# Difference attention's tail in a two-model chain: the order of its last steps and where the out-projection's third and fourth slots are split

## The chip, the cores and the metric

The kernel runs on one core of a Trainium2 chip. The metric is the device time of one execution in microseconds, as the median of several. A core has five engines that matter here: TensorE (PE, matmuls and transposes; PEld are its weight loads), VectorE (DVE), ScalarE (ACT), GpSimd (POOL), and SyncE (SP), which issues the transfers.

## The reference, cut to what matters

Two networks of two layers each are run one after the other on 512 tokens of width 1024. The change lies in the mixer of the second network, which comes once in each of its layers:

```python
def second_block(x, ...):
    h = x
    for l in range(DEPTH):                      # DEPTH = 2
        u = rms_norm_2(h, norm1_g[l])
        proj = u @ w_in[l]
        ...
        y_diff = diff_attention(dq, dk, dv, ...)
        ...
        mix = jnp.concatenate([y_pool, y_diff, y_gla], axis=-1)
        h = h + mix @ w_out[l]
        z = rms_norm_2(h, norm2_g[l])
        h = h + jnp.square(jax.nn.relu(z @ w_mlp1[l])) @ w_mlp2[l]
    return rms_norm_2(h, final_norm_g)
```

`diff_attention` has four heads. Each head takes two softmax maps over the same keys, subtracts lambda times the second from the first, multiplies the result by the values and normalises each head's 128 channels by their root mean square. `mix` has 1024 channels, so `mix @ w_out` has eight tiles of 128 to contract over: tiles 0 and 1 come from the pooling mixer, 2 to 5 from the four attention heads, 6 and 7 from the gated linear attention.

## The kernel before, in words

**Products in three terms.** Every large product is made of 128x128 weight tiles times 128x512 activations. Each operand is held as a rounded part (`hi`) and a rest (`lo`), and each tile product takes three matmuls: w_hi x hi, w_hi x lo, w_lo x hi.

**The ring (class `Ring`, L497).** Weights come in slots of 128 x 8 x 256 elements (1 MB): two 128-column output tiles with all eight contraction tiles. SP loads slot i into one of two raw buffers (`load`, L538, with the transfer on L543) as soon as slot i-1's `lo` is taken (`lo_ready`). ACT rounds it (`round_hi`, L545, on L551) and DVE takes the rest (`take_lo`, L564, on L570; or in quarters with `take_lo_part`, L554, on L559). There are three split buffers, so slot i is rounded only once slot i-3 has been used up (`slot_done`). A stage splits the slots of the next one ahead: `AHEAD` = 2.

**The stage of attention (`attention_2`, L3021).** One loop counter n runs on every engine: for n = 0 to 15 a step is one block of 128 queries of one head (head n // 4, with 4, 3, 2, 1 blocks of keys). PE makes the scores (L3091), DVE the maxima, ACT the exponentials (L3219), DVE combines the two maps into one (L3285). Two steps later PE transposes the combined map block by block (`turn`, L3119), ACT copies the result to SBUF (L3231), and one step later still PE multiplies by the values (`values`, L3130). When a head's four blocks are done, ACT squares its output (L3239), PE sums the squares over the channels with a matmul by ones (L3179, "o" in `uses`), ACT makes the inverse root (L3206, L3208), DVE scales the head's tile (L3298, `normed`), ACT rounds it (L3249, for the last tile L3253) and DVE takes its rest (`rest`, L3262). `READY` = (0, 1, 6, 7, 2, 3, 4, 5) is the order in which the eight tiles become ready; tile 5 is the last head.

From n = 16 on, the stage also begins the out-projection, for its slots 0 and 1 (96 matmuls), which are split beside the attention. The order on PE before is written out at L3180 to L3196: the first five ready tiles' w_hi x hi of slot 0 (n = 16), their w_hi x lo (n = 17), then the same of slot 1 (n = 18, 19), then the first five tiles' w_lo x hi and the next two tiles' three terms for both slots, and last tile 5's three terms for both. So both slots are complete only at the end. `turn(15)` and `values(14)` come behind the first ten of these matmuls and `values(15)` behind the second ten. On ACT, slot 2 is rounded at n = 18, ahead of the last head's squares (n = 19).

**The stage of the out-projection (`products`, L811, called through `add_projected` and `project`).** It has four slots, 0 to 3, with two of the eight output tiles each. Slots 0 and 1 are begun in attention (`begun`); PE has 2 x 48 matmuls left. DVE adds each pair of tiles to x as its slot is done (`Follow.store`, L706, with the update on L2087), ACT rounds the new x times the next norm's gain (L733) and squares it (L737), DVE takes the rest (L721), and POOL adds up the squares (L748). In the same loop, after the epilogue of slot i, ACT and DVE split slot i + 3: in the kernel before these are slot 3 and then slots 4 and 5, which are the first two of the following MLP. Since the last slot's matmuls are ordered by output tile, tile 6 can be updated when half of them are done, and tile 7 when all are. All engines meet between two stages; the profile shows it as a wait on L842 or L3060.

Of the kernel before, what the change touches and what calls it, by code (L numbers as in the profile page):

```python
# [810 lines left out]
def products(nc, k, ph, name, slots, operands, more, need, epilogue, norm, side=None, vectors=None, sums=False, late=0, begun=None):  # L811
# [14 lines left out]
    split_from = base if cold else base + AHEAD + (done > 0)  # L826
# [15 lines left out]
    with ExitStack() as ctx:  # L842
# [52 lines left out]
        def _(eng):  # L895
# [18 lines left out]
            for i, s in enumerate(slots):  # L914
# [8 lines left out]
                if base + i + SPLIT < split_to:  # L923
                    ring.round_hi(eng, base + i + SPLIT)
# [16 lines left out]
        def _(eng):  # L941
# [25 lines left out]
            for i, s in enumerate(slots):  # L967
# [9 lines left out]
                if base + i + SPLIT < split_to:  # L977
                    ring.take_lo(eng, base + i + SPLIT)
# [237 lines left out]
def project(nc, k, ph, name, slots, store, norm, room, pair, sums=True, begun=None):  # L1216
# [3 lines left out]
    def epilogue(ctx, own, wait_group, banks_free, banks):  # L1220
# [6 lines left out]
        def vec_epi(eng, g, s, sums):  # L1227
# [6 lines left out]
             begun=begun)  # L1234
# [811 lines left out]
def mixers_1(nc, k, ph, l, mod, slots_in, slots_out):  # L2046

    with ExitStack() as outer:
# [12 lines left out]
        with ExitStack() as ctx:  # L2061
# [18 lines left out]
            add_projected(nc, k, ph, f"out1{l}", slots_out, None, mod(5), (Apart(hi), Apart(lo)), room=room, begun=begun)  # L2080


def add_projected(nc, k, ph, name, slots, o, gate_col, pair, sums=True, room=None, begun=None):
# [7 lines left out]
    project(nc, k, ph, name, slots, store, o, o if room is None else room, pair, sums, begun)  # L2091
# [929 lines left out]
def attention_2(nc, k, ph, l, z, v, st, small, slots_out, o, hi, lo, out):  # L3021
# [8 lines left out]
    READY = (0, 1, 6, 7, 2, 3, 4, 5)  # L3030
    ring = k.ring
# [11 lines left out]
    for n in range(STEPS + 6):  # L3043
# [4 lines left out]
        if n >= 8 and n % 4 == 0:  # L3048
            uses.append(("o", n // 4 - 2))
# [10 lines left out]
    with ExitStack() as ctx:  # L3060
# [17 lines left out]
        def _(eng):  # L3078
# [58 lines left out]

            def high_high(i, tiles):
# [21 lines left out]
            for n in range(STEPS + 6):  # L3160
# [7 lines left out]
                if n == 3:  # L3168
                    for t in (0, 1):
                        to = bank("y", t)  # L3170
                        eng.wait_ge(y_squared, t + 1)
                        eng.matmul(to[:, :], k.sum64, o[:, 6 + t, :], start=True, stop=True).then_inc(turned, 1)
                for done in (0, 1) if n == 5 else (2, 3) if n == 6 else (n - 3,) if 7 <= n < STEPS + 3 else ():
                    values(done)
                if n >= 8 and n % 4 == 0:
                    h = n // 4 - 2
                    to = bank("o", h)
                    eng.wait_ge(squared, h + 1)
                    eng.matmul(to[:, :], k.ones, o[:, 2 + h, :], start=True, stop=True).then_inc(turned, 1)  # L3179
                if n == STEPS:  # L3180
                    high_high(0, READY[0:5])
                elif n == STEPS + 1:
                    high_low(0, READY[0:5])
                elif n == STEPS + 2:
                    high_high(1, READY[0:5])
                elif n == STEPS + 3:
                    high_low(1, READY[0:5])
# [338 lines left out]
```

## Time and profile before

| what | value |
|---|---|
| median of 3 runs | 3675.32 us (3671.45, 3675.32, 3682.2) |
| the profiled execution, its own time | 3675.79 us |
| its span, first to last instruction | 3674.0 us |
| mean granted TensorE clock, as a share of 2.4 GHz | 0.985 |
| attention's tail of layer 0, from the first L3144 to the out-projection's stage | 2665.29 to 2691.07 us |
| the same in layer 1 | 3255.22 to 3281.33 us |

Times in the trace count from the start of the span. In a timeline a line is a run of like instructions: when it started, how long it lasted, and in brackets how long its engine had been idle and what released it. Matmuls overlap, so ten of 0.39 us that follow each other take 2.43 us from the first one's start to the last one's end: they start 0.227 us apart.

### The profile page before, as it was taken

What the parts mean: (1) busy time and instruction counts of PE and PEld (TensorE: products, weight loads), DVE (VectorE), ACT (ScalarE), POOL (GpSimd) and SP (SyncE); (2) the same over time, 40 slices, a digit from 0 to 9 for tenths busy, and PEclk for the clock granted to TensorE, in tenths of its full rate; (3) what the DMA queues carried; (4) which work ended last, traced back from release to release, by engine and by line L of the source; (5) the groups of instructions that cost most, each with busy time, mean ns of one, the idle gap of its engine ahead of it and who ended that gap; (6) DMA issues with size and microseconds to landing.
All of it is one profiled execution on the core that took longest, in us unless ns stands there. A gap on an engine that the chain in (4) does not pass through costs nothing. (4 is left out here: it accounts for less than half of the span.)

```text
span 3674.0 us, 52516 instructions
## 1 busy us (share of the span) xinstructions
PE 3517.0 (96%) x22324; PEld 2800.6 (76%) x22324; DVE 1816.3 (49%) x2565; ACT 1182.1 (32%) x1641; POOL 665.2 (18%) x456
## 2 busy tenths in 40 slices
PE   7999998998999999999899999999899999989999
PEld 6888774586888788887548778887678887768887
DVE  5766636645454566564475443335543335363332
ACT  3212333524222331223263332233442223253223
POOL 4202111141202120211114121220012121001112
PEclk9999999999999999999999999999999999999999
DMA  5565421002443355542100233322032323123231
GB/s 188 177 212 160 127 81 35 7 27 70 131 150 119 116 156 180 164 142 82 40 13 24 67 89 96 99 86 88 24 104 93 103 92 94 47 66 96 93 102 58
DMA packets 445213, 358.02 MB, mean 97 GB/s; under 512 B 15990, under 2 KB 441012, under 8 KB 444980
## 3 DMA queue, kind: packets, MB, share of 16 engines
q1 hardware_dynamic: 444980, 354.67, 30.9%
q8 instruction: 177, 2.90, 0.3%
q14 instruction: 56, 0.46, 0.0%
HBM read 350.43 MB, written 2.10 MB: 96 GB/s over the span
## 5 line engine op out<-in xcount | busy, mean ns | idle before, releaser
L570 DVE TENSOR_TENSOR ring_wlo<-ring_raw,ring_whi 128x2048 fp32r<-128x2048 f32 (+3 forms) x266 | 566.2, 2129 | 379.4 <-ACT ring_whi L551 348.3
L551 ACT ACTIVATE ring_whi<-ring_raw 128x2048 fp32r<-128x2048 f32 (+3 forms) x278 | 490.2, 1764 | 661.3 <-PE f_ps L1031 248.1
L1029 PE MATMUL f_ps<-act_hi,ring_whi 128*128 128x512 f32 x1280 | 502.5, 393 | 3.3 <-DVEq L1183 3.3
L1031 PE MATMUL f_ps<-act_hi,ring_wlo 128*128 128x512 f32 x1280 | 498.6, 390 | 0.0
L1030 PE MATMUL f_ps<-act_lo,ring_whi 128*128 128x512 f32 x1280 | 498.1, 389 | 0.0
L1139 POOL TENSOR_TENSOR f_glo<-f_v,f_ghi 128x512 fp32r<-128x512 f32 x88 | 237.6, 2700 | 1052.8 <-ACT f_ghi L1131 1052.8
L1029 PEld LDWEIGHTS f_ps<-act_hi,ring_whi 128*128 128x128 f32 x1280 | 240.4, 188 | 53.7 <-DVEq L1183 5.0
L1031 PEld LDWEIGHTS f_ps<-act_hi,ring_wlo 128*128 128x128 f32 x1280 | 240.2, 188 | 51.1
L1121 ACT ACTIVATE f_t<-f_ps 128x512 f32<-128x512 f32 x88 | 52.6, 598 | 702.9 <-PE f_ps L1031 656.3
L1030 PEld LDWEIGHTS f_ps<-act_lo,ring_whi 128*128 128x128 f32 x1280 | 240.4, 188 | 49.2
L1029 PE MATMUL f_ps<-f_ghi,ring_whi 128*128 128x512 f32 x704 | 277.4, 394 | 0.0
L1031 PE MATMUL f_ps<-f_ghi,ring_wlo 128*128 128x512 f32 x704 | 274.4, 390 | 0.0
L1030 PE MATMUL f_ps<-f_glo,ring_whi 128*128 128x512 f32 x704 | 274.0, 389 | 0.0
L1169 DVE SCALAR_TENSOR_TENSOR f_u<-f_t,f_ps 128x512 f32<-128x512 f32 x88 | 60.5, 688 | 417.0 <-ACT f_t L1121 416.9
L1029 PE MATMUL in_ps<-act_hi,ring_whi 128*128 128x512 f32 (+1 forms) x640 | 251.7, 393 | 4.9 <-PEq L842 2.9
L1030 PE MATMUL in_ps<-act_lo,ring_whi 128*128 128x512 f32 (+1 forms) x640 | 249.4, 390 | 0.0
L1031 PE MATMUL in_ps<-act_hi,ring_wlo 128*128 128x512 f32 (+1 forms) x640 | 249.2, 389 | 0.0
L444 DVE SCALAR_TENSOR_TENSOR f_ada_acc<-f_ada_raw,cond,f_ada_acc 128x256 f32<-128x256 f32 x448 | 217.2, 485 | 20.8 <-DVE f_ada_acc L444 0.5
L1139 POOL TENSOR_TENSOR mlp_glo<-mlp_v,mlp_ghi 128x512 fp32r<-128x512 f32 x64 | 132.1, 2082 | 502.3 <-ACT mlp_ghi L1131 502.3
L1029 PE MATMUL mlp_ps<-act_hi,ring_whi 128*128 128x512 f32 x512 | 201.6, 394 | 6.3 <-PEq L842 6.3
L1030 PE MATMUL mlp_ps<-act_lo,ring_whi 128*128 128x512 f32 x512 | 200.2, 391 | 0.0
L1031 PE MATMUL mlp_ps<-act_hi,ring_wlo 128*128 128x512 f32 x512 | 200.2, 391 | 0.0
(597 smaller groups left out, 6048.6 us busy)
## 6 DMA issues: line engine op xcount, KB each, us to landing
ring_raw<-in_w_ff_in SPq DMA_DIRECT2D x176, 512.0 KB, 4.8
f_ada_raw<-in_w_ada SPq DMA_DIRECT2D x128, 512.0 KB, 5.4
ring_raw<-in_w_mlp SPq DMA_DIRECT2D x64, 1024.0 KB, 5.2
ring_raw<-in_w_in SPq DMA_DIRECT2D x42, 1024.0 KB, 5.1
ring_raw<-in_w_ff_out SPq DMA_DIRECT2D x32, 768.0 KB, 4.6
ring_raw<-in_w_ff_out SPq DMA_DIRECT2D x32, 640.0 KB, 4.2
ring_raw<-in_w_out SPq DMA_DIRECT2D x16, 1024.0 KB, 5.3
ada_raw<-in_w_ada SPq DMA_DIRECT2D x16, 512.0 KB, 7.5
```

The costliest lines, as they stand in the source:

```text
L444: ins = eng.scalar_tensor_tensor(out=a, in0=raw, scalar=cond[:, q:q + 1], in1=a, op0=ALU.mult, op1=ALU.add)
L551: eng.activation(self.w_hi[:, i % self.SPLIT, 0:s.nk, 0:w], self.raw[:, i % self.RAW, 0:s.nk, 0:w], ACT.Copy)\
L570: eng.tensor_tensor(self.w_lo[:, i % self.SPLIT, 0:s.nk, 0:w], self.raw[:, i % self.RAW, 0:s.nk, 0:w], self.w_hi[:, i % self.SPLIT, 0:s.nk ...
L1029: eng.matmul(out, wh, o_hi[:, a, :], start=(s.first and q == 0), stop=False)
L1030: eng.matmul(out, wh, o_lo[:, a, :], start=False, stop=False)
L1031: return eng.matmul(out, wl, o_hi[:, a, :], start=False, stop=(s.last and q == s.nk - 1))
L1121: eng.activation(t[:, n % 2, 0, :], banks(g)[0][:, :], ACT.Tanh, scale=0.5).then_inc(t_ready, 1)
L1139: eng.tensor_tensor(g_lo[:, s.index + b, :], v[:, n % 2, b, :], g_hi[:, s.index + b, :].bitcast(F32), ALU.subtract).then_inc(glo_ready, 1)
L1169: eng.scalar_tensor_tensor(out=u[:, 0, :], in0=t[:, n % 2, 0, :], scalar=1.0, in1=banks(g)[0][:, :], op0=ALU.add, op1=ALU.mult).then_inc(u ...
```

## The change

In attention, the last head's sums and normalisation move (`SUM_AT`, `NORM_AT`): the third head's by one step, the fourth's from PE's loop to a place behind it. On PE, nothing of slot 0 is multiplied at n = 16; `turn(15)` runs there behind `values(13)`, `values(15)` behind the first ten matmuls, and slot 0 is completed before slot 1 begins. ACT rounds slots 2 and 3 behind the last tile, DVE takes both rests there, and the stage of the out-projection splits from slot 4 on (`split=4`). For the first network's out-projection `split=3` is what stood there before.

```diff
@@ -808,7 +808,7 @@
                                          in1=self.inv[0], op0=ALU.mult, op1=ALU.mult)
-def products(nc, k, ph, name, slots, operands, more, need, epilogue, norm, side=None, vectors=None, sums=False, late=0, begun=None):
+def products(nc, k, ph, name, slots, operands, more, need, epilogue, norm, side=None, vectors=None, sums=False, late=0, begun=None, split=0):
@@ -823,7 +823,7 @@
     cold = base in ring.starts
     end = ring.run_end[base]
     done = len(begun) if begun else 0
-    split_from = base if cold else base + AHEAD + (done > 0)
+    split_from = base if cold else base + (split or AHEAD)
     split_to = min(base + n + AHEAD, end)
     load_from = base if cold else min(base + AHEAD + RAW, end)
     load_to = min(base + n + AHEAD + RAW, end)
@@ -920,7 +920,7 @@
                             loaded = True
                         sums.square(eng, s.index)
                         sums.square(eng, s.index + 1)
-                if base + i + SPLIT < split_to:
+                if split_from <= base + i + SPLIT < split_to:
                     ring.round_hi(eng, base + i + SPLIT)
                 if s.last:
                     act_epi(eng, g, s, 1)
@@ -974,7 +974,7 @@
                     if kind is Late and g == 5:
                         norm.renew(eng)
                     g += 1
-                if base + i + SPLIT < split_to:
+                if split_from <= base + i + SPLIT < split_to:
                     ring.take_lo(eng, base + i + SPLIT)
                 for t in beside(i):
                     side.sum(eng, t)
@@ -2077,10 +2077,10 @@
             tmp = ups[0][:, :].rearrange("p (q v) -> p q v", q=4)
             rwkv_states(nc, k, ph, l, z_rw, feat, carry, Wm, Qm, yl, slots_out, o, tmp, hi, lo, begun)
             room = Wm[:, :, :, :].rearrange("p q c v -> p (q c v)").rearrange("p (t s) -> p t s", s=S)
-            add_projected(nc, k, ph, f"out1{l}", slots_out, None, mod(5), (Apart(hi), Apart(lo)), room=room, begun=begun)
-
-
-def add_projected(nc, k, ph, name, slots, o, gate_col, pair, sums=True, room=None, begun=None):
+            add_projected(nc, k, ph, f"out1{l}", slots_out, None, mod(5), (Apart(hi), Apart(lo)), room=room, begun=begun, split=3)
+
+
+def add_projected(nc, k, ph, name, slots, o, gate_col, pair, sums=True, room=None, begun=None, split=0):
     def store(eng, m, c, ps):
         if gate_col is None:
@@ -2088,7 +2088,7 @@
         return eng.scalar_tensor_tensor(out=k.x[:, m, c], in0=ps, scalar=gate_col[:, m:m + 1], in1=k.x[:, m, c],
                                         op0=ALU.mult, op1=ALU.add)
-    project(nc, k, ph, name, slots, store, o, o if room is None else room, pair, sums, begun)
+    project(nc, k, ph, name, slots, store, o, o if room is None else room, pair, sums, begun, split)
 LEVELS = 5
@@ -3028,6 +3028,7 @@
     H, STEPS = 4, 16
     SCALE = (P // 2) ** -0.5
     READY = (0, 1, 6, 7, 2, 3, 4, 5)
+    SUM_AT, NORM_AT = (8, 12, 17, 20), (9, 13, 18, 21)
     ring = k.ring
     base = ring.next
     assert ring.slots[base:base + len(slots_out)] == slots_out
@@ -3045,8 +3046,8 @@
             uses.append(("turn", n - 2))
         if n == 3:
             uses += [("y", 0), ("y", 1)]
-        if n >= 8 and n % 4 == 0:
-            uses.append(("o", n // 4 - 2))
+        if n in SUM_AT:
+            uses.append(("o", SUM_AT.index(n)))
     place = {use: i for i, use in enumerate(uses)}
     def at(n):
@@ -3135,6 +3136,11 @@
                 c, w = slots_out[i].tiles[b]
                 return part[:, (base + i) % Ring.SPLIT, a, c:c + w]
+            def add_up(h):
+                to = bank("o", h)
+                eng.wait_ge(squared, h + 1)
+                eng.matmul(to[:, :], k.ones, o[:, 2 + h, :], start=True, stop=True).then_inc(turned, 1)
+
             def high_high(i, tiles):
                 eng.wait_ge(exp_done, 2 * STEPS - 2 + 2 * i)
                 eng.wait_ge(ring.hi_ready, base + i + 1)
@@ -3170,30 +3176,27 @@
                         to = bank("y", t)
                         eng.wait_ge(y_squared, t + 1)
                         eng.matmul(to[:, :], k.sum64, o[:, 6 + t, :], start=True, stop=True).then_inc(turned, 1)
+                if n == STEPS + 1:
+                    add_up(2)
                 for done in (0, 1) if n == 5 else (2, 3) if n == 6 else (n - 3,) if 7 <= n < STEPS + 3 else ():
                     values(done)
-                if n >= 8 and n % 4 == 0:
-                    h = n // 4 - 2
-                    to = bank("o", h)
-                    eng.wait_ge(squared, h + 1)
-                    eng.matmul(to[:, :], k.ones, o[:, 2 + h, :], start=True, stop=True).then_inc(turned, 1)
-                if n == STEPS:
+                if n in SUM_AT[0:2]:
+                    add_up(SUM_AT.index(n))
+                if n == STEPS + 1:
                     high_high(0, READY[0:5])
-                elif n == STEPS + 1:
-                    high_low(0, READY[0:5])
                 elif n == STEPS + 2:
-                    high_high(1, READY[0:5])
-                elif n == STEPS + 3:
-                    high_low(1, READY[0:5])
-            for i in (0, 1):
-                low_high(i, READY[0:5])
-                high_high(i, READY[5:7])
-                high_low(i, READY[5:7])
-                low_high(i, READY[5:7])
-            for i in (0, 1):
-                high_high(i, READY[7:])
-                high_low(i, READY[7:])
-                low_high(i, READY[7:]).then_inc(ring.slot_done, 1)
+                    high_low(0, READY[0:3])
+            add_up(3)
+            high_low(0, READY[3:5])
+            low_high(0, READY[0:5])
+            for part in (high_high, high_low, low_high):
+                part(0, READY[5:7])
+            high_high(0, READY[7:])
+            high_low(0, READY[7:])
+            low_high(0, READY[7:]).then_inc(ring.slot_done, 1)
+            high_high(1, READY)
+            high_low(1, READY)
+            low_high(1, READY).then_inc(ring.slot_done, 1)
         @block.scalar
         def _(eng):
@@ -3237,8 +3240,8 @@
                     h = n // 4 - 1
                     eng.wait_ge(valued, 4 * h + 4)
                     eng.activation(o[:, 2 + h, :], po[h % 2][:, :], ACT.Square).then_inc(squared, 1)
-                if n >= 8 and n % 4 == 0:
-                    h = n // 4 - 2
+                if n in SUM_AT:
+                    h = SUM_AT.index(n)
                     inverse(("o", h), o[:, 2 + h, :], P, logged, inv_ready)
                 if n in (5, 6, 9, 10, 11, 15, 19):
                     a = READY[(5, 6, 9, 10, 11, 15, 19).index(n)]
@@ -3247,10 +3250,12 @@
                     elif a > 1:
                         eng.wait_ge(normed, a - 1)
                     eng.activation(hi[a], o[:, a, :], ACT.Copy).then_inc(hi_ready, 1)
-                if n in (13, 14, 18):
-                    ring.round_hi(eng, base + (13, 14, 18).index(n))
+                if n in (13, 14):
+                    ring.round_hi(eng, base + n - 13)
             eng.wait_ge(normed, H)
             eng.activation(hi[5], o[:, 5, :], ACT.Copy).then_inc(hi_ready, 1)
+            ring.round_hi(eng, base + 2)
+            ring.round_hi(eng, base + 3)
         @block.vector
         def _(eng):
@@ -3292,26 +3297,26 @@
                         eng.wait_ge(y_scaled, t + 1)
                         eng.scalar_tensor_tensor(out=o[:, 6 + t, :], in0=o[:, 6 + t, :], scalar=0.5, in1=silu[:, t, :],
                                                  op0=ALU.mult, op1=ALU.mult).then_inc(y_done, 1)
-                if n >= 9 and n % 4 == 1:
-                    h = n // 4 - 2
+                if n in NORM_AT:
+                    h = NORM_AT.index(n)
                     eng.wait_ge(inv_ready, h + 1)
                     eng.scalar_tensor_tensor(out=o[:, 2 + h, :], in0=po[h % 2][:, :], scalar=gain[:, h:h + 1],
                                              in1=o[:, 2 + h, :], op0=ALU.mult, op1=ALU.mult).then_inc(normed, 1)
                 if n in (8, 10, 12, 14, 15):
                     rest((8, 10, 12, 14, 15).index(n))
-                if STEPS <= n < STEPS + 4:
-                    i, q = base + (n - STEPS) // 2, (0, 4)[n % 2]
-                    ring.take_lo_part(eng, i, q)
-                    ring.take_lo_part(eng, i, q + 2)
-                if n == STEPS + 3:
-                    rest(5)
+                if n == STEPS:
+                    for q in range(0, KC, 2):
+                        ring.take_lo_part(eng, base, q)
+                elif n in (STEPS + 1, STEPS + 2):
+                    if n == STEPS + 2:
+                        rest(5)
+                    for q in ((0, 2), (4, 6))[n - STEPS - 1]:
+                        ring.take_lo_part(eng, base + 1, q)
                 elif n == STEPS + 4:
                     rest(6)
-                    ring.take_lo_part(eng, base + 2, 0)
-                    ring.take_lo_part(eng, base + 2, 2)
             rest(7)
-            ring.take_lo_part(eng, base + 2, 4)
-            ring.take_lo_part(eng, base + 2, 6)
+            ring.take_lo(eng, base + 2)
+            ring.take_lo(eng, base + 3)
 MIXED_AT_2 = 58368
@@ -3336,7 +3341,7 @@
         attention_2(nc, k, ph, l, z, v, st, small, slots_out, o, hi, lo, begun)
         at = AT_2["norm2_g_2"]
         add_projected(nc, k, ph, f"out2{l}", slots_out, None, None, (Apart(hi), Apart(lo)),
-                      {"gain": k.vec2[:, at:at + DT], "second": None}, room=z[:, 0:3, :], begun=begun)
+                      {"gain": k.vec2[:, at:at + DT], "second": None}, room=z[:, 0:3, :], begun=begun, split=4)
 class Chip:
```

The two hunks that pass `split` through `project` are left out.

## Rows read from the trace of the kernel before

**Rows 1.** The page, part 1: TensorE's busy time, share and instructions.

```profile
PE 3517.0 (96%) x22324; PEld 2800.6 (76%) x22324; DVE 1816.3 (49%) x2565; ACT 1182.1 (32%) x1641; POOL 665.2 (18%) x456
```

**Rows 2.** Timeline of TensorE, layer 0: start us, us, instruction, count, idle before.

```profile
2668.00 0.27 PE L3119 MATMUL dif_pp<-ident,dif_prob 128*128 128x128 f32 x1
...
2668.48 2.53 PE L3150 MATMUL out_ps<-o_lo,ring_whi 128*128 128x512 f32 x10
...
2673.38 2.43 PE L3150 MATMUL out_ps<-o_lo,ring_whi 128*128 128x512 f32 x10
2676.91 1.10 PE L3179 MATMUL dif_pp<-o_cols,ones 128*128 128x512 f32 x2 [1.10 <-ACT o_cols L3239]
...
2691.07 0.47 PE L1029 MATMUL out_ps<-o_hi,ring_whi 128*128 128x512 f32 x1 [0.32 <-PEq L3060]
```

**Rows 3.** Timeline of ScalarE, layer 0, attention's tail.

```profile
2668.37 0.28 ACT L3231 ACTIVATE dif_pt<-dif_pp 128x128 f32<-128x128 f32 x1 [1.13 <-PE dif_pp L3119]
2674.37 1.91 ACT L551 ACTIVATE ring_whi<-ring_raw 128x2048 fp32r<-128x2048 f32 x1 [5.72 <-DMA ring_raw<-in_w_out]
2676.19 0.58 ACT L3239 ACTIVATE o_cols<-dif_po 128x512 f32<-128x512 f32 x1
```

**Rows 4.** Timeline of TensorE, layer 1, attention's tail.

```profile
3255.22 4.43 PE L3144 MATMUL out_ps<-o_hi,ring_whi 128*128 128x512 f32 x10
...
3267.16 1.10 PE L3179 MATMUL dif_pp<-o_cols,ones 128*128 128x512 f32 x2
```

**Rows 5.** Timeline of TensorE: the last matmul before the MLP, and four first matmuls of stages.

```profile
2712.70 0.39 PE L1031 MATMUL out_ps<-o_hi,ring_wlo 128*128 128x512 f32 x1
2716.25 0.76 PE L1029 MATMUL mlp_ps<-act_hi,ring_whi 128*128 128x512 f32 x1 [3.17 <-PEq L842]
...
3306.48 0.77 PE L1029 MATMUL mlp_ps<-act_hi,ring_whi 128*128 128x512 f32 x1 [3.13 <-PEq L842]
...
3069.36 0.40 PE L1029 MATMUL in_ps<-act_hi,ring_whi 128*16 128x512 f32 x1 [1.16 <-PEq L842]
...
2482.19 0.39 PE L1029 MATMUL in_ps<-act_hi,ring_whi 128*16 128x512 f32 x1 [1.73 <-PEq L842]
```

**Rows 6.** Timeline of VectorE, layer 0, stage of the out-projection.

```profile
2691.07 1.29 DVE L2087 TENSOR_TENSOR x_cols<-out_ps,x_cols 128x512 f32<-128x512 f32 x2 [8.29 <-PEq L3060]
...
2710.33 2.31 DVE L570 TENSOR_TENSOR ring_wlo<-ring_raw,ring_whi 128x2048 fp32r<-128x2048 f32 x1 [1.00 <-ACT ring_whi L551]
2712.56 0.68 DVE L2087 TENSOR_TENSOR x_cols<-out_ps,x_cols 128x512 f32<-128x512 f32 x1
...
2714.70 0.68 DVE L2087 TENSOR_TENSOR x_cols<-out_ps,x_cols 128x512 f32<-128x512 f32 x1
```

**Rows 7.** Timelines of ScalarE and GpSimd, the same stage.

```profile
2694.08 1.90 ACT L551 ACTIVATE ring_whi<-ring_raw 128x2048 fp32r<-128x2048 f32 x1
...
2714.59 1.31 POOL L748 TENSOR_TENSOR rstd_x<-rstd_x,z 128x512 f32<-128x512 f32 x1 [4.10 <-ACT z L737]
```

**Rows 8.** Stretches: length, busy time by engine, granted clock, DMA share, GB/s.

```profile
2658.00:2661.00 3.00, 2.63 (x16) 2.14 (x15) 2.86 (x10) 3.00 (x7) 0.00 (x0) 0.50 0.00 0
...
2716.20:2719.00 2.80, 2.75 (x7) 2.20 (x8) 0.75 (x1) 2.64 (x3) 0.00 (x0) 0.50 0.43 148
...
3306.40:3309.60 3.20, 3.12 (x7) 2.51 (x8) 0.75 (x1) 2.63 (x3) 0.00 (x0) 0.50 0.37 131
```

**Rows 9.** Timeline of VectorE, layer 0, attention's tail.

```profile
2664.19 0.35 DVE L3285 SCALAR_TENSOR_TENSOR dif_prob<-dif_prob,mix_small 128x128 f32<-128x128 f32 x1
...
2667.95 3.69 DVE L559 TENSOR_TENSOR ring_wlo<-ring_raw,ring_whi 128x512 fp32r<-128x512 f32 x6
...
2680.88 0.69 DVE L3262 TENSOR_TENSOR o_lo<-o_cols,o_hi 128x512 fp32r<-128x512 f32 x1 [0.70 <-ACT o_hi L3253]
2681.49 1.29 DVE L559 TENSOR_TENSOR ring_wlo<-ring_raw,ring_whi 128x512 fp32r<-128x512 f32 x2
```

**Rows 10.** Transfers of 2600 to 2620: two ring loads issued together, us to landing.

```profile
ring_raw<-in_w_out SPq DMA_DIRECT2D x2, 1024.0 KB, 7.3
```

More of the change, by code:

```diff
@@ L1213, in project_slots, with project @@
     return slots
-def project(nc, k, ph, name, slots, store, norm, room, pair, sums=True, begun=None):
+def project(nc, k, ph, name, slots, store, norm, room, pair, sums=True, begun=None, split=0):
     def epilogue(ctx, own, wait_group, banks_free, banks):
@@ L1233, in project @@
     products(nc, k, ph, name, slots, {"h": pair}, 0, lambda eng, own, base, s, q: None, epilogue, norm, sums=sums,
-             begun=begun)
+             begun=begun, split=split)
 def finish(nc, k, ph, out, gain):
```

## The prediction, made before the changed kernel ran

> **What bounds the kernel.** I read the page first: TensorE is busy for 3517 of 3674 us [rows 1]. So time can come only from stretches in which TensorE is idle, or busy at the lower of its two clock levels. Then I read TensorE's timeline around both tails of attention, and after it, for each idle stretch, the timeline of the engine that ended it.
>
> In layer 0 the tail has one hole: 1.10 us in front of the last head's sum of squares, ended by ScalarE's square [rows 2]. ScalarE shows why it was late: it had stood 5.72 us for the load of slot 2, rounded that slot, and only then, at 2676.19, squared a head whose values had long been there [rows 3]. In layer 1 there is no hole: the sum at 3267.16 has no idle time before it, since TensorE itself was late; ten matmuls took 4.43 us there against 2.43 us in layer 0 [rows 2, 4].
>
> The second hole is one that the edit of attention does not name. Between the out-projection and the MLP TensorE stands 3.17 us in layer 0 and 3.13 us in layer 1 [rows 5]. The last matmul ends at 2713.09, but VectorE, still taking slot 5's rest until 2712.6, updates output tile 6 only then, and tile 7 at 2714.70 [rows 6]. GpSimd adds tile 6's square until 2715.90, and 0.35 us later the next stage begins [rows 5, 7]. Tile 6 could have been updated about 5 us earlier, when half of the last slot was done. VectorE is behind because it enters the stage with two finished slots to add up and splits three slots, each turn taking (2712.56 - 2691.07) / 3 = 7.16 us [rows 6]. The first of the three is slot 3.
>
> The third thing to see is the granted clock. Behind both holes of 3.1 us it is 0.50, the level of 1.2 GHz, for the first seven matmuls [rows 8]; behind stage changes with 1.16 and 1.73 us of idle time the first matmul takes 0.40 and 0.39 us, as at 2.4 GHz [rows 5].
>
> **The change, part by part.**
>
> *Nothing is computed that was not.* The 96 matmuls of slots 0 and 1, the transposes, the four quarter takes and the splits are the same; only their places differ. The guard on the split and `split=3` leave the first network as it is. So the sum is of idle time and clock alone.
>
> *turn(15) and values(15) first.* The map of step 15 is ready at 2664.54 [rows 9], 3.5 us before its transpose ran at 2668.00 [rows 2], so moving turn(15) up costs no wait. Values(15) now stands ahead of the second group of ten, so 10 x 0.227 = 2.3 us earlier: about 2668.5 instead of 2670.8 [rows 2]. As slot 2's rounding no longer stands in front, ScalarE can square at about 2668.9, 7.3 us earlier than at 2676.19 [rows 3]. Six matmuls (1.4 us) cover the square of 0.58 us. The 1.10 us go: **1.10 us in layer 0, 0 in layer 1**. Bounds: nothing, if the square comes late anyway, and 1.10 in both layers, if TensorE were at full clock in layer 1 as well; I take what this execution shows.
>
> *Slot 0 completed before slot 1.* This shortens the cover of the last head's chain. From the square's start to tile 5's rest it is 2681.57 - 2676.19 = 5.4 us [rows 3, 9]. TensorE has 6 + 4 + 10 + 12 = 32 matmuls and the sum in front of tile 5, 32 x 0.227 + 0.6 = 7.9 us. It arrives 2.5 us after the data: price zero, with that margin. VectorE's six quarter takes (3.69 us [rows 9]) now stand ahead of the third head's scaling, which ends near 2669.0; tile 4 is wanted after 2674. Slot 1 then runs its 48 matmuls, 10.9 us, with everything ready.
>
> *Slots 2 and 3 split in attention.* Slot 2's load is issued when slot 0's rest is taken, about 2667.0, slot 3's after slot 1's, about 2670.8. ScalarE rounds slot 2 at 2674 to 2676, waits for slot 0 to be done (some 11 us before the stage ends), rounds slot 3 in 1.9 us, and VectorE takes it in 2.3 us. TensorE is in slot 1 for all of it, and VectorE had stood idle for 8.29 us there [rows 6]. Cost zero; were the cover gone, 4.2 us per layer.
>
> *The stage of the out-projection, T from its start.* Without slot 3, VectorE adds up slot 0 by T+3.4 and slot 1 by T+6.9. ScalarE can round slot 4 at T+6.7, if its load is there. SyncE now finds nothing to wait for and issues slots 4 and 5 at once; two such loads took 7.3 us [rows 10]. So slot 4's rest is taken between T+10.9 and T+12.2, just as slot 2's matmuls end (T+11). Slot 2's turn of 7.2 us lets tile 6 be updated at T+18.3 to T+19.5, where it was T+21.5. GpSimd's add, which ended 3.3 us behind that update [rows 6, 7], ends at T+21.6 to T+22.9. TensorE ends at T+22.0. So tile 7's update comes right behind it: 0.1 + 0.68 + 0.35 us, 1.13 us of idle time. The row nearest to this is the change of stage with 1.16 us, which has the same epilogue without the backlog; the other is 1.73 us [rows 5]. I take 1.16: **2.01 us in layer 0, 1.97 in layer 1**. Bounds: 1.73 us, and nothing gained at all.
>
> *The clock behind it.* Seven matmuls took 2.80 and 3.20 us at 1.2 GHz [rows 8]; at 0.227 us they take 1.59. If the level stays up, as it does behind 1.16 us [rows 5], that gives 1.2 + 1.6: **2.8 us**. Bounds: nothing, and 2.8.
>
> On this the Trainium skill ("TensorE: Matmul & The Clock Gate", section "Why this matters for your kernels") asks for no long idle gaps between bursts of matmuls. The trace bears that out at the change of stage, but not in the midst of attention, where the clock is 0.50 though TensorE is busy 2.63 of 3 us [rows 8]. By that rule the sum keeps the 2.8 us; by the stretch in attention it might lose them, which is the first rival.
>
> **Sum.** 1.10 + 2.01 + 1.97 + 2.8 = 7.9 us. The profiled execution took 3675.79 us, so 3667.9 by its own time. It lies 0.5 us above the median, so the median goes to 3667.4.
>
> **The rivals.**
>
> *The clock falls all the same.* For it: the 0.50 in attention. Against: 1.16 and 1.73 us without a fall. Gain 5.1 us, 3670.2. 15%.
>
> *The gap to the MLP stays.* If slots 4 and 5 land later than about T+8, or the block's end hangs on something else than tile 6's chain, only the 1.10 us are left, 3674.2. Against it: every step of the late chain is in the rows. 8%.
>
> *More than forecast.* Layer 1's tail loses 2 us to the lower level [rows 4]. If with other phases it falls less often there, or the hole of layer 0 was typical of both layers, 2 to 4 us come on top: 3664. 13%.
>
> *Slower: tile 5 late in slot 0.* Before, 84 matmuls stood ahead of tile 5's first use, now 42, and all 48 of slot 1 are queued behind the wait. It begins to cost when the chain from the square is longer than 7.9 us, and makes the kernel slower when it is over about 12 us per layer, more than twice the 5.4 us measured; with 16 us it would be 3675 + 8 = 3683. 4%.
>
> That the edit does nothing is not among them: its instructions are on the executed path in both layers.
>
> **How the numbers follow.** Forecast 60%, rivals 15, 8, 13 and 4%. The three runs of before lie 3.9 us below and 6.9 us above their median, so an outcome scatters by some 3 us around each case. The range goes from 3661 (the larger gain less the scatter) to 3673 (the clock's rival and the scatter). A measurement of this kernel can tell about 0.3%, 11 us, from no change. The forecast of 7.9 us lies inside: 3664.3 would have to be passed. From the larger gain half its chance and from the forecast a quarter: faster 0.22. Slower by over 11 us needs the last rival at its worst or a bad scatter: 0.03. The rest, 0.75, is within.
>
> **What would show it.** In the changed trace: no idle time before L3179 in layer 0; ScalarE's last square (L3239) ahead of L551; the stage of the out-projection with two L570, not three; tile 6's update more than 2 us ahead of the last matmul's end; 1.1 to 1.3 us of idle time before the MLP's first matmul, with later ones 0.227 us apart. I am wrong if tile 6's update still follows the last matmul, if TensorE waits in front of L3144 for tile 5, or if the clock behind the shorter gap is 0.50.

## The result and the profile after

The changed kernel took 3660.11 us in the median of 7 runs, the kernel before 3673.19 us in the median of 7. The medians lie 13.1 us apart; the ratio over all these runs is 0.9962 with a 95% interval of 0.9953 to 0.9971: 14.0 us faster, between 10.7 and 17.3. The median lies 0.9 us below the range that was forecast (3661 to 3673), and the gain of 14.0 us is more than the 11 us (0.3%) that I had taken as the least that can be told. The profiled execution took 3657.22 us, with a span of 3655.5 us.

The timeline of TensorE in layer 0's tail of the changed kernel (the sum of squares is now on L3142, the orders of slots 0 and 1 on L3150, L3156, L3162):

```profile
2659.38 0.30 PE L3120 MATMUL dif_pp<-ident,dif_prob 128*128 128x128 f32 x1 [0.23 <-DVE dif_prob L3290]
...
2663.22 0.38 PE L3131 MATMUL dif_po<-dif_pt,dif_v 128*128 128x128 f32 x2
2663.36 1.64 PE L3156 MATMUL out_ps<-o_lo,ring_whi 128*128 128x512 f32 x6
2664.84 1.02 PE L3142 MATMUL dif_pp<-o_cols,ones 128*128 128x512 f32 x2
...
2671.64 0.62 PE L3150 MATMUL out_ps<-o_hi,ring_whi 128*128 128x512 f32 x2
```

The last map's values end at 2663.6, six matmuls cover the square, and nothing stands idle ahead of the sum, where there were 1.10 us [rows 2]. ScalarE squares at 2663.64, right behind the values, and rounds slots 2 and 3 later; slot 3 only once slot 0 is done:

```profile
2663.64 0.60 ACT L3242 ACTIVATE o_cols<-dif_po 128x512 f32<-128x512 f32 x1 [1.62 <-PE dif_po L3131]
...
2668.61 1.90 ACT L551 ACTIVATE ring_whi<-ring_raw 128x2048 fp32r<-128x2048 f32 x1
2673.25 1.92 ACT L551 ACTIVATE ring_whi<-ring_raw 128x2048 fp32r<-128x2048 f32 x1 [2.75 <-PE out_ps L3162]
```

VectorE in layer 0: the rest of tile 5, then the stage of the out-projection, which begins at 2684.36 and has two splits instead of three:

```profile
2668.73 0.69 DVE L3267 TENSOR_TENSOR o_lo<-o_cols,o_hi 128x512 fp32r<-128x512 f32 x1 [0.70 <-ACT o_hi L3256]
...
2684.36 1.29 DVE L2087 TENSOR_TENSOR x_cols<-out_ps,x_cols 128x512 f32<-128x512 f32 x2 [6.86 <-PEq L3061]
...
2692.59 2.31 DVE L570 TENSOR_TENSOR ring_wlo<-ring_raw,ring_whi 128x2048 fp32r<-128x2048 f32 x1 [1.00 <-ACT ring_whi L551]
2695.54 1.29 DVE L2087 TENSOR_TENSOR x_cols<-out_ps,x_cols 128x512 f32<-128x512 f32 x2 [0.65 <-PE out_ps L1031]
...
2700.49 2.31 DVE L570 TENSOR_TENSOR ring_wlo<-ring_raw,ring_whi 128x2048 fp32r<-128x2048 f32 x1 [1.00 <-ACT ring_whi L551]
2702.72 0.68 DVE L2087 TENSOR_TENSOR x_cols<-out_ps,x_cols 128x512 f32<-128x512 f32 x1
...
2706.42 0.69 DVE L2087 TENSOR_TENSOR x_cols<-out_ps,x_cols 128x512 f32<-128x512 f32 x1 [1.48 <-PE out_ps L1031]
```

Tile 6 is updated 18.36 us into the stage; it was 21.49 us [rows 6]. VectorE now waits for TensorE at 2695.54 and at 2706.42 (0.65 and 1.48 us); before, it waited for TensorE nowhere within this stage. The first matmuls of the MLP, layer 0 and layer 1, and the granted clock of the stretches behind them (the column behind the five engines, as in [rows 8]):

```profile
2707.55 0.47 PE L1029 MATMUL mlp_ps<-act_hi,ring_whi 128*128 128x512 f32 x1 [1.17 <-PEq L842]
...
3289.33 0.47 PE L1029 MATMUL mlp_ps<-act_hi,ring_whi 128*128 128x512 f32 x1 [1.17 <-PEq L842]
```

```profile
2707.50:2710.30 2.80, 2.75 (x12) 2.32 (x13) 0.75 (x1) 2.64 (x3) 0.00 (x0) 1.00 0.07 21
...
3289.30:3292.50 3.20, 3.17 (x14) 2.65 (x15) 0.75 (x1) 2.64 (x3) 0.00 (x0) 1.00 0.01 2
```

Twelve and fourteen matmuls fit where seven did [rows 8]. So far the trace shows the steps of layer 0 and of both handovers as they were forecast. But the two profiled spans differ by 18.5 us, not by 7.9, and TensorE starts its first product of the first feed-forward at 59.22 us against 63.25 us, long before the first changed instruction. The experiments therefore had two tasks: to tell the handover's share from the tail's, and to find where the rest comes from.

For this I cut TensorE's timeline of each profile at the first matmuls of its stages. "Tail" runs from the last pair of transposes to the stage of the out-projection, "stage" from there to the MLP, "MLP" to the next stage.

### The profile page after: what moved, and what is told of

Its sections match the earlier page's. It is cut to its first block and busy times, and to the rows that moved or that the text cites. A ratio compares the mean times of both kernels' runs of the same rounds, so it can differ in the third digit from the quotient of the medians.

```text
span 3655.5 us, 52508 instructions
## 1 busy us (share of the span) xinstructions
PE 3508.0 (96%) x22324; PEld 2794.0 (76%) x22324; DVE 1814.5 (50%) x2559; ACT 1182.2 (32%) x1641; POOL 664.3 (18%) x456
## 5 line engine op out<-in xcount | busy, mean ns | idle before, releaser
L1029 PE MATMUL mlp_ps<-mlp_ghi,ring_whi 128*128 128x512 f32 x512 | 199.3, 389 | 0.0
```

The costliest lines, as they stand in the source:

```text
L1029: eng.matmul(out, wh, o_hi[:, a, :], start=(s.first and q == 0), stop=False)
```

## The experiments

The theories that the expectations name: A, the change is worth what its own stretches show, and the rest is scatter; B, the tail is worth more in most executions than in the profiled one; C, a part of the gain goes with the program as it happens to be built, above all the early start; D, the handover is worth more in whole runs than its stretches show.

All times are against the kernel of before on the same chip.

**The changed kernel again, three times.** No edit.

> The changed kernel once more, unedited, to size what its runs scatter by. Theory A (the change is worth what its own stretches show: 6.9 us at the two handovers to the MLP and 1.4 + 2.3 us in the two tails, 10.6 us in all, and the rest of the 14 us is scatter): 8 to 13 us faster than before. Theory B (the tail is worth more in most executions than in the one profiled): 13 to 17 us faster. In the profile both expect 1.17 us of idle time ahead of the MLP in both layers, with the clock at 1.00 behind it.

> The changed kernel unedited, a third profile. Both tails 26.6 us, both gaps 1.17 us with the clock at 1.00 behind. Theory C: its first stage starts at 59 to 61 us again. Theory A: it may start at 63 as well.

> The changed kernel once more, timed on the same chip as the two above. Theory A: between 10 and 14 us faster over all calls; Theory C: 13 to 14 us again, as in the two timed runs of this very program, with its first stage at 59 to 61 us.

The two timed ones: ratios 0.9963 (0.9951 to 0.9976) and 0.9958 (0.9945 to 0.9970), 13.6 and 15.4 us faster. With the first measurement and the one below, four measurements lie between 13.6 and 15.4 us. All tails took 26.6 us, all gaps 1.17 us. The starts were 60.86, 60.43 and 62.28 us, and the latest start belongs to the measurement with the largest gain. By the difference of medians the four gains are 13.1, 14.6, 16.8 and 11.4 us; I go by the ratios.

**The kernel of before again.** No edit; the last one was timed against the same kernel, as a null.

> The kernel of before, unedited, for a second look at its two tails. Theory A (the tail's gain is the hole and little else): both tails, from the last pair of transposes to the stage of the out-projection, take 27.5 to 28 us. Theory B (most executions lose more there than the profiled one, by waits or by the lower clock): one or both take 29 us or more, against 26.63 us in all four tails of the changed kernel seen so far. The gap to the MLP is 3.1 us with a granted clock of 0.50 behind it.

> As the run before it: a third look at the kernel of before. Theory A: tails of 27.5 to 28 us. Theory B: 29 us or more. The gap to the MLP 3.1 us, clock 0.50.

> The kernel of before, unedited, timed against itself: the null. Same time; an interval that leaves out 1 by more than 0.1% would say that unedited programs differ by as much as the part that is open. Theory C: it starts its first stage at 63 us once more, as in three of three profiles.

The null gave 1.0000 (0.9992 to 1.0009). Its start was 60.14 us, after 63.25, 62.96 and 63.11 in the three earlier profiles of the very same program: so the start goes neither with the edit nor with the program as built, and Theory C falls as to the start. The tails took 27.3 to 28.9 us; the hole ahead of the sum was there in both layers of two of these profiles, unlike the one I had read. Theory B's 29 us was not reached; one tail of the six, at 28.9 us, came near it. The sum of squares in layer 1 of the execution before_p1:

```profile
3263.96 1.10 PE L3179 MATMUL dif_pp<-o_cols,ones 128*128 128x512 f32 x2 [1.04 <-ACT o_cols L3239]
```

**Nulls with a longer program.** In the last stage (the changed kernel had 4):

```diff
             ph.clear(eng)
+            for j in range(4):      # 40 in null_before40
+                eng.memset(k.sin[:, 0, 8 * j:8 * j + 8], 0.0)
```

> The kernel of before with four tiny memsets on GpSimd, of a table no longer used, beside the last stage; they are off every path. The first 63 us of the trace are what this is about: before that point the code of the kernels is one and the same, yet TensorE's first product of the first stage started at 63.0 to 63.3 us in all three profiles of before and at 59.2 and 60.9 in both of the changed kernel. Theory A (that start is scatter from run to run): same time as before, start at either. Theory C (it goes with the program as built, by accident, and 3 to 4 us of the change's 14 have nothing to do with the edit): a start near 60 and 3 to 4 us faster, or a start at 63 and the same time.

> The changed kernel with the same four memsets. Theory A: 13 to 14 us faster than before whatever its start. Theory C: if it starts at 63 it is only 10 us faster than before; if near 60, 14.

> As the first, with 40 memsets, so that the program's length changes by more. Theory A: same time as before. Theory C: as above, start and time go together.

Ratios 0.9993 (0.9985 to 1.0002) with a start of 59.27 us, 0.9961 (0.9949 to 0.9974) with 60.83 us, and 1.0001 (0.9992 to 1.0010) with 62.47 us. An early start does not make the time of the changed kernel. With these profiles there is a sample: six of the kernel before and five of the changed kernel (the nulls with memsets counted in), with twelve and ten tails.

**Slot 3 split in the stage of the out-projection again.**

```diff
-            ring.round_hi(eng, base + 3)
...
-            ring.take_lo(eng, base + 3)
...
-..., begun=begun, split=4)
+..., begun=begun, split=3)
```

> The tail of the changed kernel, but slot 3 is split in the stage of the out-projection again, so that only the new order of attention is left. Theory A: the handover's 6.9 us are lost, 3 to 4 us faster than before are left; the gap to the MLP is 3.1 us again, the clock behind it 0.50. Theory B: 7 us are left. A third (the handover has nothing to do with slot 3's split): nothing is lost, 14 us faster as the full change.

0.9982 (0.9973 to 0.9991): 6.6 us faster than before, 7.4 short of the full change. VectorE's end of the stage and the MLP's start in layer 0:

```profile
2706.83 2.30 DVE L570 TENSOR_TENSOR ring_wlo<-ring_raw,ring_whi 128x2048 fp32r<-128x2048 f32 x1 [1.01 <-ACT ring_whi L551]
2709.05 0.68 DVE L2087 TENSOR_TENSOR x_cols<-out_ps,x_cols 128x512 f32<-128x512 f32 x1
```

```profile
2712.74 0.47 PE L1029 MATMUL mlp_ps<-act_hi,ring_whi 128*128 128x512 f32 x1 [3.12 <-PEq L842]
2713.04 0.39 PE L1030 MATMUL mlp_ps<-act_lo,ring_whi 128*128 128x512 f32 x1
```

Tile 6 is back at 21.5 us from the stage's start (2687.59), and the gap at 3.12 us. Slot 3's split is what shortens it. The remaining order of attention is worth 6.6 us by the clock, with an interval of 3.3 to 9.9; Theory A's 3 to 4 us are in it, Theory B's 7 us as well, so this run does not decide between them.

**The handover alone, in the kernel of before.** The old tail stays; the MLP's stage does slot 5 itself.

```diff
-    split_from = base if cold else base + AHEAD + (done > 0)
-    split_to = min(base + n + AHEAD, end)
-    load_from = base if cold else min(base + AHEAD + RAW, end)
-    load_to = min(base + n + AHEAD + RAW, end)
+    split_from = base if cold else base + AHEAD + (done > 0) - (name[0:3] == "mlp")
+    split_to = min(base + n + AHEAD - (name[0:4] == "out2"), end)
+    load_from = base if cold else min(base + AHEAD + RAW - (name[0:3] == "mlp"), end)
+    load_to = min(base + n + AHEAD + RAW - (name[0:4] == "out2"), end)
```

> The kernel of before with its old tail; only slot 5 (the MLP's second) is loaded, rounded and its rest taken by the MLP's own stage, so that VectorE has two splits and not three in the stage of the out-projection. If that backlog is the cause of the long gap, the gap to the MLP is 1.17 us and the clock stays at 1.00, as with the change. By the stretches (Theory A) that is worth 7.1 us: 3 to 4 us short of what would be needed for the untouched stretches to matter. Theory D (the handover is worth more in whole runs than its stretches show): 10 us or more. The tails stay at 27.3 to 28.9 us.

0.9985 (0.9976 to 0.9994): 5.5 us faster. The gap is 1.17 us in both layers and the clock stays up, so the backlog is the cause whichever split is removed from it. The edit has a price of its own, which I had not expected: TensorE waits in the MLP for the rest of a slot.

```profile
2711.73 0.47 PE L1029 MATMUL mlp_ps<-act_hi,ring_whi 128*128 128x512 f32 x1 [1.17 <-PEq L842]
2726.11 0.50 PE L1029 MATMUL mlp_ps<-act_hi,ring_whi 128*128 128x512 f32 x1 [1.49 <-DVE ring_wlo L570]
```

The wait comes in both layers, and the two MLPs take 3.6 us more than in the changed kernel, which leaves a gain of 3.4 us by the stretches. Theory D forecast 10 us or more for this run, which is outside its interval of 2.2 to 8.8 us. Without the edit's own price the handover would be worth 5.5 + 3.6 = 9.1 us, between 5.8 and 12.4, so this run does not exclude that it is worth more than its 6.9 us.

**A longer gap in the changed kernel.** Two and three additions on GpSimd hold the stage's end:

```diff
+            if name.startswith("out2"):
+                for j in range(2):      # 3 in pad3
+                    eng.tensor_tensor(k.pad[j], k.pad[3], k.pad[4], ALU.add)
...
+        k.pad = [z[:, t, :] for t in range(3, 8)]
```

> The changed kernel with two more additions of 128x512 on GpSimd behind its last one in the stage of the out-projection, 1.3 us each; they hold the stage's end and nothing else. The gap to the MLP becomes 2.7 us. If the length of the gap alone is what brings the clock down, it may stay up here; if anything over 2 us does it, the first matmuls of the MLP run at 1.2 GHz. The stage itself is 1.5 us longer per layer.

> The same with three additions: the gap becomes 4.0 us. The theory that the clock falls behind the long gap, and that this is the second half of the handover's gain: clock 0.50 behind it in both layers, 1.2 to 1.6 us lost there beside the 2.9 us of the gap. The rival (the clock fell for what VectorE's backlog did, not for the gap): 1.00.

Each was executed once, in 3669.07 and 3676.36 us, so their whole times say little. TensorE in layer 0 with two additions, then the stretches behind the gap in layer 0 with two and with three, and in layer 1 with three:

```profile
2715.87 0.47 PE L1032 MATMUL mlp_ps<-act_hi,ring_whi 128*128 128x512 f32 x1 [2.49 <-PEq L842]
2716.18 0.40 PE L1033 MATMUL mlp_ps<-act_lo,ring_whi 128*128 128x512 f32 x1
...
2717.49 0.63 PE L1032 MATMUL mlp_ps<-act_hi,ring_whi 128*128 128x512 f32 x1
```

```profile
2715.80:2719.00 3.20, 3.13 (x10) 2.56 (x11) 0.75 (x1) 2.64 (x3) 0.00 (x0) 0.71 0.02 7
```

```profile
2719.30:2722.50 3.20, 3.15 (x9) 2.54 (x10) 0.75 (x1) 2.64 (x3) 0.00 (x0) 0.59 0.03 7
...
3306.90:3310.10 3.20, 3.16 (x8) 2.54 (x9) 0.75 (x1) 2.63 (x3) 0.00 (x0) 0.51 0.00 0
```

With gaps of 2.49, 2.48 and twice 3.70 us the clock falls in all four cases: behind the last one at once (0.51), in the other three only after two to five matmuls at 2.4 GHz. The MLP takes 353.3 to 353.4 and 358.4 us, as before; with 1.17 us it has fallen in none of the cases seen (sixteen in eight profiles). So the gap, and not VectorE's backlog as such, costs the second half of the handover. Here the Trainium skill's request for no long idle gaps between bursts of matmuls ("TensorE: Matmul & The Clock Gate", "Why this matters for your kernels") agrees with the trace in its direction. The length from which a gap costs something is taken from these runs, and here a gap of 2.49 us was already too long.

**ScalarE's and TensorE's order in the tail.** First the square ahead of slot 2's rounding, in the kernel of before:

```diff
-                if n in (13, 14, 18):
-                    ring.round_hi(eng, base + (13, 14, 18).index(n))
+                if n in (13, 14):
+                    ring.round_hi(eng, base + n - 13)
...
             eng.activation(hi[5], o[:, 5, :], ACT.Copy).then_inc(hi_ready, 1)
+            ring.round_hi(eng, base + 2)
```

(and VectorE's quarters of slot 2's rest behind `rest(7)`).

> The kernel of before with one move: ScalarE rounds slot 2, and VectorE takes its rest, behind the last tile and not ahead of the last head's square. Theory A: the hole of 1.10 us ahead of the sum in layer 0 goes, 0 to 2 us faster. Theory B: if ScalarE's wait for the load costs more in most executions, or pulls the clock down, 3 to 6 us faster. The gap to the MLP stays at 3.1 us in both.

0.9990 (0.9980 to 1.0000): 3.7 us faster, with an interval that begins at nothing. Both tails took 26.2 us with nothing idle ahead of the sum. That is 0.4 us less than in the changed kernel (26.6 us): this one move gives all that the tail gains, without TensorE's new order. What the new order adds is that slot 0 is complete early, which slot 3's rounding waits for (the wait for L3162 at 2673.25 above), and so the handover. No run joined this move to another way of relieving the handover. Then the opposite, the changed kernel with slot 2 rounded ahead of the last square, by ScalarE's lines the other way round (VectorE's order stays that of the changed kernel):

> The changed kernel with one move back: ScalarE rounds slot 2 ahead of the last head's square, as before. Slot 2's load lands about 5.3 us after slot 0's rest is taken; the rounding takes 1.9 us and only then comes the square, while TensorE has 1.5 us of work left ahead of the sum. If the order on ScalarE is what the early last map needs, TensorE waits 4 to 5 us ahead of the sum in each layer and 8 to 10 of the change's 14 us are lost. If slot-by-slot order alone carried the tail, nothing is lost.

```profile
2666.23 1.64 PE L3156 MATMUL out_ps<-o_lo,ring_whi 128*128 128x512 f32 x6
2672.06 1.95 PE L3142 MATMUL dif_pp<-o_cols,ones 128*128 128x512 f32 x2 [4.19 <-ACT o_cols L3242]
2673.02 2.69 PE L3156 MATMUL out_ps<-o_lo,ring_whi 128*128 128x512 f32 x4
```

```profile
2669.52 1.91 ACT L551 ACTIVATE ring_whi<-ring_raw 128x2048 fp32r<-128x2048 f32 x1 [4.63 <-DMA ring_raw<-in_w_out]
2671.34 0.58 ACT L3242 ACTIVATE o_cols<-dif_po 128x512 f32<-128x512 f32 x1
```

0.9996 (0.9987 to 1.0005): nearly the whole gain is gone. ScalarE stands 4.63 us for the load, TensorE 4.19 us for the square, and behind the wait the four matmuls take 2.69 us, as the clock has fallen. The tails are 32.6 and 32.7 us. The last run, late_maps, puts the old place of the last two maps back as well:

```diff
-    SUM_AT, NORM_AT = (8, 12, 17, 20), (9, 13, 18, 21)
+    SUM_AT, NORM_AT = (8, 12, 16, 20), (9, 13, 17, 21)
...
-                if n == STEPS + 1:
+                if n == STEPS:
                     high_high(0, READY[0:5])
-                elif n == STEPS + 2:
-                    high_low(0, READY[0:3])
+                elif n == STEPS + 1:
+                    high_low(0, READY[0:5])
```

> The changed kernel with slots completed one by one and slots 2 and 3 split in attention, but the last two maps' transposes and values stand behind the groups of ten matmuls and slot 2's rounding ahead of the last square, as before. The cover that slot 1's matmuls gave is gone: the load of slot 2 lands about 5.3 us after slot 0's rest is taken, the rounding takes 1.9, the square 0.6, so TensorE waits 3 to 4 us per layer ahead of the last sum. Theory A and B: 6 to 8 us slower than the full change, so 6 to 8 us faster than before; if ScalarE's order has no weight, as fast as the full change. The gap to the MLP is 1.17 us with the clock at 1.00 behind it.

0.9996 (0.9987 to 1.0005), with 3.61 and 3.35 us of idle time ahead of the sum and tails of 31.9 and 31.7 us. I had expected 6 to 8 us of gain to be left; the lower clock behind the wait was missing from that estimate. Completing slot 0 first without ScalarE's new order costs about what the handover brings.

## Why the prediction was wrong

The sample, cut into stretches (means of six and of five profiles; us):

```
stretch                              before (6)   changed (5)   gain
stages of out-projection, each          25.17        23.20      2 x 1.97
MLP of layer 0                         353.25       351.71          1.54
MLP of layer 1                         358.27       356.77          1.50
tails, each                             27.88        26.63      2 x 1.25
attention ahead of the tails, each      53.78        54.10     -2 x 0.32
start to the first feed-forward         61.87        60.72          1.2
end of first network's mixer, layer 0   42.18        39.85          2.3
span up to the last stage             3661.8       3649.6          12.2
```

The granted clock (the column behind the five engines) over a tail of layer 1, before and changed:

```profile
3252.40:3281.30 28.90, 28.60 (x115) 22.09 (x116) 12.07 (x22) 8.15 (x14) 0.00 (x0) 0.89 0.22 73
```

```profile
3239.50:3266.10 26.60, 26.31 (x115) 20.80 (x115) 14.08 (x20) 10.12 (x15) 0.00 (x0) 0.98 0.25 79
```

- *Handover.* Forecast 3.98 us of idle time and 2.8 us of clock, found 3.9 and 3.0. Slot 4's rest was forecast at T+10.9 to T+12.2 and was ready at T+10.5. Tile 6 was forecast at T+18.3 to T+19.5 and came at T+18.36, the gap at 1.16 and came at 1.17, the clock stayed up. Right in size and mechanism, by the stretches; the rivals that the gap stays and that the clock falls are both out.
- *Tail: a term too small.* I took 1.10 us in layer 0 and nothing in layer 1, because this one execution showed no hole there; the sample gives 2.5 us for both. The hole is there in nine of twelve tails of before, with 0.8 to 1.1 us. In the three without it TensorE was late because over 6 us of the tail ran at the lower clock, and those tails are the longest, 28.9 us. Among the changed kernel's ten tails none had over 1.3 us at the lower clock, and their lengths lie within 26.6 and 26.7 us (mean clocks of 0.89 and 0.98 in the two lines above). "No hole" was thus not "nothing to gain". The prediction's own rival "more than forecast" had named both causes, the hole in both layers and the lower clock in layer 1; both came true, with 1.4 us on top and not 2 to 4. Its evidence for the clock was read too coarsely: it set the first ten matmuls of layer 1's tail, 4.43 us, against the second ten of layer 0, 2.43 us; the first ten of layer 0 took 2.88 us. That ScalarE's square has to stand ahead of slot 2's rounding is shown in either order of TensorE (square_first, round_first).
- *Tile 5's chain.* Rest ready at 2669.4, first use at 2671.64: 2.2 us of margin against 2.5 forecast. The rival that ends slower did not come near its point.
- *The base.* The forecast started from a median of three runs, 3675.32 us. The median of seven was 3673.19 us, and on three other occasions it was 3673.1 to 3673.7. So 2.1 of the 7.3 us between the forecast of 3667.4 and the measured 3660.11 are the base's scatter and not the change's.
- *The step that failed most* is the last one, "so the median goes to 3667.4": that the sum of one execution's stretches is what the medians differ by, with 3 us of scatter around it. The stretches that the edit touches give 3.9 + 3.0 + 2.5 = 9.5 us; the measurement gives 14.0, and four measurements by their ratios agree within 1.8 us. The terms forecast, 7.9 us, were 1.6 us too small by the stretches; the other 4 to 5 us stand in no term at all, and the range had no room for them. It should have reached below 3661 for the scatter of before alone, whose own three runs lay 11 us apart. The chance of 0.22 for faster by over 0.3% was too small for the same reason.

**What stays open** is where those 4 to 5 us come from. The profiled spans differ by 12.2 us in the mean, so some 2 of them are in no profile of the sample. In the profiles the changed kernel gains another 2.3 us in the mixer of the first network, where its code is the same. This stretch takes 39.0 to 43.1 us in single executions and its length follows the granted clock; 39.0 was seen three times in five with the changed kernel and never in six with that of before, but also with square_first and round_first (39.1), and 43 with split_back, late_maps and pad3, which have the changed kernel's order of slots. So these single profiles don't tie it to the new order of work. It may be chance in a small sample, or a clock phase that goes with the program. The start at 59 to 63 us, my other suspect, is not tied to the edit or to the program as built, since the unedited kernel of before showed both; in this sample it makes 1.2 us all the same, by chance as far as is known. No run told the two explanations of the mixer's stretch apart, and I don't settle on one. Split_back and round_first, too, measured 4 us faster than their stretches add up to, late_maps and handover_alone 2 us, square_first 0.3 us. The largest of these belong to kernels with TensorE's new order, but each has an interval of some 3 us to either side, so that they don't show a cause.

## What to carry to other kernels

Look for the next stage change behind the edited stage: half of this gain came some 20 us later, where VectorE had a backlog. Moving one split into a stretch in which VectorE stood idle removed the backlog, and with it the gap: one of 3.1 us had pulled the clock down, one of 1.2 us did not. Before an early load or rounding is put on an engine's queue, see what it waits for and what short step on the critical chain stands behind it; here the place of one rounding on ScalarE was worth 4 us in one kernel (with VectorE's takes moved along) and 12 us in the other, each give or take some 3 us. And read a stretch in several executions before a term is set to nothing: one without a hole can be the one that loses most, by the clock.

## What the runs showed of the hardware

- The clock fell behind gaps of 2.49 and 2.48 us (pad2, layers 0 and 1), though it had stayed at 1.00 behind 1.73 us [rows 5], and it did so more than a microsecond after the matmuls had begun again: five started some 0.23 us apart, later ones 0.43 us.
- A gap of 3.12 us in split_back let the first three matmuls run at 2.4 GHz as well, one of 3.17 us in square_first the first five, while in the profile of before the clock was down from the first one on, behind 3.17 us too. The MLP of layer 0 took 353.1 to 353.4 us in all of them, against 351.7 us behind gaps of 1.17 us.
- Code that no edit touched, the end of the first network's mixer in layer 0, took 39.0 us in the profile of the changed kernel and 43.0 us in that of before, with a mean granted clock of 1.00 and 0.89. TensorE was busy 35.74 and 39.94 us there for the same 316 matmuls: 4 us from the clock, more than the whole tail gained.
